# First row of x and two weight tiles in pieces, and five matmuls on zeros ahead of them

### What is the reference?

```python
def _layer(x, p_l, ...):
    xn = _rmsnorm(x, attn_norm_w)
    proj = xn @ w_in
    ...
    hy, q_lat, kv_lat, k_rope = proj[..., :o1], proj[..., o1:o2], proj[..., o2:o3], proj[..., o3:]
    y_hy = _hyena(hy, ...)
    y_mla = _mla(q_lat, kv_lat, k_rope, ...)
    mix = jnp.concatenate([_rmsnorm(y_hy, ...), _rmsnorm(y_mla, ...)], axis=-1)
    x = x + mix @ w_out
    h = _rmsnorm(x, mlp_norm_w) @ w_mlp1
    x = x + jnp.square(jax.nn.relu(h)) @ w_mlp2
    gate = jax.nn.sigmoid(x @ w_ple_gate)
    x = x + gate * _rmsnorm(p_l @ w_ple_proj, ple_norm_w)
    return x
```

### What does the change do?

Row 0 of x is loaded as 512 and 768 columns, and tiles 0 and 1 of the weights as 128 and 896 columns. The first pieces share one semaphore. Row 1 of x is now issued ahead of the weights' second pieces. ScalarE and VectorE split each piece by itself. TensorE takes row 0 by piece: chunk 0 of both tiles, then chunks 1 and 2. Before it, GpSimd zeroes a tile `warm` of 128 x 320, and TensorE runs five fp32 matmuls on it into bank 7, whose content isn't used. The counts of four semaphores are raised to match. The diff, without the semaphores' renumbering:

```diff
--- before.py
+++ after.py
@@ -168,6 +168,7 @@
         raw = [at(f"raw{s}", T, X0 + 5248 + 5120 * s) for s in range(2)]
         fmask = at("fmask", LAGS, X0 + 15488)
         kvb = [at(f"kvb{s}", KVR, 208256 + 640 * s) for s in range(2)]
+        warm = at("warm", 2 * KVR, 208256)
 
 
         KT = at("KT", NH * T, 8192, parts=QK)
@@ -396,23 +397,26 @@
             def rows(k):
 
                 if k >= XRAW:
-                    sp.wait_ge(x_lo, k - XRAW + 1)
-                    sp.wait_ge(x_hi, k - XRAW + 1)
+                    sp.wait_ge(x_lo, k - XRAW + 2)
+                    sp.wait_ge(x_hi, k - XRAW + 2)
                 load(xraw[k % XRAW][:, :], cols(A["xT"], k, T), x_in[k % XRAW])
 
             def tokens(t):
 
                 if 2 <= t < XTOK:
-                    sp.wait_ge(x_lo, t + 2)
+                    sp.wait_ge(x_lo, t + 3)
                 if t >= XTOK:
                     sp.wait_ge(x_sq, t - XTOK + 1)
                 load(xtok[t % XTOK][:, :], A["xtok"][t], slot_in[t % XTOK])
 
             load(prm[:, :], A["prm"], prm_in)
-            rows(0)
-            load(wraw[0][:, :], A["wz"][0], wz_in[0])
-            load(wraw[1][:, :], A["wz"][1], wz_in[1])
+            load(xraw[0][:, 0:BANK], A["xT"][:, 0:BANK], first_in)
+            for i in range(2):
+                load(wraw[i][:, 0:P], A["wz"][i][:, 0:P], first_in)
+            load(xraw[0][:, BANK:], A["xT"][:, BANK:T], x_in[0])
             rows(1)
+            for i in range(2):
+                load(wraw[i][:, P:], A["wz"][i][:, P:], wz_in[i])
             load(feat[:, :], A["feat"], filt_in)
             load(fw1[:, :], A["fw1"], filt_in)
             load(fw2[:, :], A["fw2"], filt_in)
@@ -546,18 +550,39 @@
 
                 for w, x, ready in ((wh, XH, x_hi), (wh, XL, x_lo), (wl, XH, w_lo)):
                     if first and w is wh:
-                        pe.wait_ge(ready, k + 1)
-                    if k == 0:
-                        pe.wait_ge(w_hi if w is wh else w_lo, i + 1)
+                        pe.wait_ge(ready, k + 2)
+                    if k == first:
+                        pe.wait_ge(w_hi if w is wh else w_lo, i + 3)
                     for a, n in CHUNKS:
                         ins = mm(acc(i)[:, a:a + n], cols(w[i % 3], k, P), x[:, k * T + a:k * T + a + n],
                                  start=k == 0 and w is wh and x is XH, stop=k == KD - 1 and w is wl)
                 if last:
                     ins.then_inc(pz_mm, 1)
 
+            def warm_up():
+
+                pe.wait_ge(const_ready, 2)
+                for n in range(5):
+                    mm(bank(7, 2 * KVR), warm[:, 0:P], warm[:, :], start=True, stop=True)
+
+            def first_row():
+
+                for part, chunks in ((1, CHUNKS[0:1]), (2, CHUNKS[1:])):
+                    for i in range(2):
+                        for w, x, ready in ((wh, XH, x_hi), (wh, XL, x_lo), (wl, XH, w_lo)):
+                            if w is wh:
+                                pe.wait_ge(ready, part)
+                            if part == 1:
+                                pe.wait_ge(w_hi if w is wh else w_lo, i + 1)
+                            for a, n in chunks:
+                                mm(acc(i)[:, a:a + n], cols(w[i], 0, P), x[:, a:a + n],
+                                   start=w is wh and x is XH, stop=False)
+
             def shared_first(aside):
 
-                for k in range(KD):
+                first_row()
+                aside[0]()
+                for k in range(1, KD):
                     for i in range(2):
                         products(i, k, True, k == KD - 1)
                     if k in aside:
@@ -952,6 +977,7 @@
                             ins = split_part(r, G_MLP2 + j // 3, j % 3, hidden_pair, (k,), KD * q, 4 * KD - 1)
                         ins.then_inc(ring_used, 1)
 
+            warm_up()
             shared_first({0: lambda: (filter_layer(0, 0), filter_layer(0, 1)), 1: lambda: filter_layer(0, 2)})
             shared(2, {0: lambda: (filter_layer(1, 0), filter_layer(1, 1)), 1: lambda: filter_layer(1, 2),
                        4: lambda: spread_rx(0), 6: lambda: spread_rx(1)})
@@ -1046,6 +1072,17 @@
                 act.wait_ge(x_in[k % XRAW], 16 * (k // XRAW + 1))
                 fn(cols(XH, k, T), xraw[k % XRAW][:, :], ACT.Identity, scale=par("attn_norm", k)).then_inc(x_hi, 1)
 
+            def first_high(part):
+                a, b = ((0, BANK), (BANK, T))[part]
+                act.wait_ge(*((x_in[0], 16) if part else (first_in, 48)))
+                fn(XH[:, a:b], xraw[0][:, a:b], ACT.Identity, scale=par("attn_norm", 0)).then_inc(x_hi, 1)
+
+            def first_split(i, part):
+                a, b = ((0, P), (P, TILE))[part]
+                if part:
+                    act.wait_ge(wz_in[i], 16)
+                fn(wh[i][:, a:b], wraw[i][:, a:b], ACT.Copy).then_inc(w_hi, 1)
+
             def x_square(t):
 
                 x = xtok[t % XTOK][:, :]
@@ -1212,10 +1249,13 @@
             act.wait_ge(const_ready, 1)
             fn(qr[:, :], half[:, 0:2], ACT.Identity)
             act.wait_ge(prm_in, 16)
-            x_high(0)
-            split(0)
-            split(1)
+            first_high(0)
+            first_split(0, 0)
+            first_split(1, 0)
+            first_high(1)
             x_high(1)
+            first_split(0, 1)
+            first_split(1, 1)
             x_high(2)
             filter_turns(0, 0)
             filter_turns(0, 1)
@@ -1383,6 +1423,7 @@
                     ALU.subtract).then_inc(h_lo, 1)
 
             G.memset(half[:, :], -0.5).then_inc(const_ready, 1)
+            G.memset(warm[:, :], 0.0).then_inc(const_ready, 1)
 
             pool.wait_ge(const_ready, 1)
             pool.wait_ge(ms_ready, 1)
@@ -1456,9 +1497,19 @@
                 V_.reciprocal(x, x).then_inc(done, 1)
 
             def x_low(k):
-                dve.wait_ge(x_hi, k + 1)
+                dve.wait_ge(x_hi, k + 2)
                 axpy(cols(XL, k, T), xraw[k % XRAW][:, :], par("attn_norm", k), cols(XH, k, T).bitcast(F32), ALU.subtract
                      ).then_inc(x_lo, 1)
+
+            def first_low(part):
+                a, b = ((0, BANK), (BANK, T))[part]
+                dve.wait_ge(x_hi, part + 1)
+                axpy(XL[:, a:b], xraw[0][:, a:b], par("attn_norm", 0), XH[:, a:b].bitcast(F32), ALU.subtract).then_inc(x_lo, 1)
+
+            def first_weight(i, part):
+                a, b = ((0, P), (P, TILE))[part]
+                dve.wait_ge(w_hi, 2 * part + i + 1)
+                tt(wl[i][:, a:b], wraw[i][:, a:b], wh[i][:, a:b].bitcast(F32), ALU.subtract).then_inc(w_lo, 1)
 
             def argument(layer):
 
@@ -1513,10 +1564,13 @@
             tt(fturn[:, 2:3], par("filt_b2"), fturn[:, 0:1], ALU.mult).then_inc(filt_step, 1)
             dve.wait_ge(filt_step, 3)
             dve.sem_inc(turn_ready, 1)
-            x_low(0)
-            low(0)
-            low(1)
+            first_low(0)
+            first_weight(0, 0)
+            first_weight(1, 0)
+            first_low(1)
             x_low(1)
+            first_weight(0, 1)
+            first_weight(1, 1)
             x_low(2)
             x_low(3)
             argument(0)
```

More of the change, by code:

```diff
@@ L300, in build @@
         y_out = sem("y_out")
-        const_ready = sem("const_ready")
+        const_ready, first_in = sem("const_ready"), sem("first_in")
         turn_ready, filt_mm, filt_lin, filt_arg, filt_sin, hst_ready, filt_step = [
@@ L426, in _ @@
             tokens(1)
-            sp.wait_ge(w_lo, 1)
+            sp.wait_ge(w_lo, 3)
             load(wraw[0][:, :], A["wz"][2], wz_in[0])
@@ L434, in _ @@
                     load(ones[:, :], A["con"][:, P:2 * P], con_in)
-            sp.wait_ge(w_lo, 2)
+            sp.wait_ge(w_lo, 4)
             load(wraw[1][:, :], A["wz"][3], wz_in[1])
@@ L448, in _ @@
             for i in range(4, 2 * CT):
-                sp.wait_ge(w_lo, i - 1)
+                sp.wait_ge(w_lo, i + 1)
                 load(wraw[i % 2][:, :], A["wz"][i], wz_in[i % 2])
@@ L1070, in raw_copy @@
                 if i == 0:
-                    act.wait_ge(x_lo, KD)
+                    act.wait_ge(x_lo, KD + 1)
                 fn(raw[i][:, :], acc(i), ACT.Copy).then_inc(raw_ev, 1)
@@ L1474, in low @@
             def low(i):
-                dve.wait_ge(w_hi, i + 1)
+                dve.wait_ge(w_hi, i + 3)
                 tt(wl[i % 3][:, :], wraw[i % 2][:, :], wh[i % 3][:, :].bitcast(F32), ALU.subtract).then_inc(w_lo, 1)
```

### What does the profiler show before the change?

One profiled execution on the slowest core, in us unless ns is written; L12 is line 12 of the kernel. 1 busy time (PEld: TensorE's weight loads), 2 busy tenths in 40 slices (PEclk: granted clock), 3 DMA queues, 4 the chain that ended last, 5 costly groups with the idle time before them and its releaser, 6 DMA issues. The chain is left out here.

```text
span 515.4 us, 7384 instructions; the slowest of 8 cores (512.8 to 515.4 us)
## 1 busy us (share of the span) xinstructions
PE 475.8 (92%) x2894; PEld 404.4 (78%) x2894; DVE 357.8 (69%) x418; ACT 260.3 (51%) x520; POOL 115.1 (22%) x79
## 2 busy tenths in 40 slices
PE   1999999999999999777687999999999999999996
PEld 1687787888899755434343789999999999999996
DVE  2470788815272469999997557647899987576765
ACT  3596534321145398555654112253666666554653
POOL 0000410000000156678655701011422232000000
PEclk9999999999999999889978999999999999999998
DMA  8989620210060100000000760214986789888811
GB/s 205 331 276 260 188 81 2 92 57 26 1 205 27 61 1 1 1 1 0 2 0 0 198 224 2 79 45 126 315 275 228 263 279 271 269 252 257 243 46 51
DMA packets 19226, 67.48 MB, mean 131 GB/s; under 512 B 2583, under 2 KB 3543, under 8 KB 18936
## 3 DMA queue, kind: packets, MB, share of 16 engines
q1 hardware_dynamic: 19192, 67.01, 41.5%
HBM read 66.35 MB, written 0.66 MB: 130 GB/s over the span
## 5 line engine op out<-in xcount | busy, mean ns | idle before, releaser
L1442 DVE TENSOR_TENSOR wsl<-ring,wsh 128x1024 fp32r<-128x1024 f32 x69 | 90.8, 1338 | 22.6 <-ACT wsh L1209 22.4
L1209 ACT ACTIVATE wsh<-ring 128x1024 fp32r<-128x1024 f32 x69 | 72.9, 1059 | 36.4 <-PE ps L902 36.4
L901 PE MATMUL ps<-xwp,wsh 128*128 128x320 f32 x256 | 66.4, 347 | 0.0
L901 PE MATMUL ps<-hidp,wsh 128*128 128x320 f32 x256 | 66.1, 346 | 0.0
L553 PE MATMUL ps<-XH,wh 128*128 128x512 f32 (+1 forms) x192 | 51.0, 374 | 12.0 <-ACT wh L1059 11.2
L902 PE MATMUL ps<-xwp,wsl 128*128 128x160 f32 x256 | 60.4, 236 | 0.0
L902 PE MATMUL ps<-hidp,wsl 128*128 128x160 f32 x256 | 60.4, 236 | 0.0
L1367 POOL TENSOR_TENSOR Y<-Y,prod 128x512 f32<-128x512 f32 (+1 forms) x30 | 52.2, 1752 | 28.8 <-DVE prod L1442 27.4
L553 PEld LDWEIGHTS ps<-XH,wh 128*128 128x128 f32 x192 | 32.5, 192 | 20.9 <-issue 13.9
L902 PEld LDWEIGHTS ps<-hidp,wsl 128*128 128x128 f32 x256 | 48.9, 191 | 0.0
L553 PE MATMUL ps<-XL,wh 128*128 128x512 f32 (+1 forms) x192 | 48.9, 363 | 0.0
(11 more groups left out here) (239 smaller groups left out, 985.7 us busy)
## 6 DMA issues: line engine op xcount, KB each, us to landing
ring<-ring SPq DMA_DIRECT2D x81, 512.0 KB, 5.6
xraw<-xT SPq DMA_DIRECT2D x8, 640.0 KB, 11.8
xtok<-xtok SPq DMA_DIRECT2D x10, 512.0 KB, 7.5
ring<-wz SPq DMA_DIRECT2D x8, 512.0 KB, 8.8
early<-ring SPq DMA_DIRECT2D x3, 512.0 KB, 6.1
wql<-wql SPq DMA_DIRECT2D x1, 1024.0 KB, 5.5
plew<-plew SPq DMA_DIRECT2D x1, 1024.0 KB, 13.5
fmask<-mask SPq DMA_DIRECT2D x2, 384.0 KB, 13.5
```

Source lines behind the costliest of these rows:

```text
L901: mm(out, cols(wsh[i % SPLIT], k, P), moving, start=k0 + k == 0, stop=k0 + k == last)
L1209: fn(wsh[i % SPLIT][:, :], raw_tile(r)[:, :], ACT.Copy).then_inc(ws_hi, 1)
L1442: return V_.tensor_tensor(out, a, b, op)
```

### What were the times without the change?

| | before |
|---|---|
| time, median of 3 runs | 517.44 us (516.67 to 518.01) |
| the profiled execution's own time | 517.24 us |
| its span, slowest core | 515.4 us |
| spans of the 8 cores | 512.8 to 515.4 us |
| TensorE busy | 475.8 us (92%) |
| VectorE, ScalarE, GpSimd busy | 357.8, 260.3, 115.1 us |
| granted TensorE clock, mean of each core | 0.977 to 0.986 |
| PE busy and DMA share in 5 to 10 us | 0.00 us, 1.00 |
| the same in 10 to 15 us | 3.82 us, 0.99 |
| the same in 30 to 40 us | 10.00 us, 0.80 |
| the same in 40 to 50 us | 10.00 us, 0.98 |
| landing of `xo`, after its issue at 41.49 us | 16.1 us |

### Faster or slower?

Run time went up by 0.74%.

The change made the kernel slower: 521.07 us in the median of 4 runs (520.94 to 521.64) against 517.06 us before (with one run more than in the table above), a ratio of 1.0074 with a 95% interval of 1.0057 to 1.0091. The profiled execution took 521.64 us; its slowest core spans 519.9 us. (In all comparisons here, executions in which one die or both ran slower at a lower clock are left out.)

A forecast was written before the change was run, and what follows sets the result against it. TensorE was taken to set the pace to about 200 us. An earlier start of 4 us plus 3.1 us of pace, cut to 4.3 us at row 2, less 0.5 us, left 3.8 us: 513.6 us, range 511.9 to 516.2.

The forecast's parts named there:

- TensorE sets the pace from its first matmul, and what is taken from the start is carried to the end: From 11.18 to about 200 us TensorE hardly rests, so time taken from the start stays gained unless a load interferes.
- The first pieces land near 6 us at about 300 GB/s, and the first product begins near 7 us: Ahead of row 0: smaller first pieces land near 6 us instead of 8.7, giving a 4 us earlier start.
- The five matmuls bring the clock up, and row 0 then costs 3.1 us less: Before row 0: matmuls on zeros fill about 1 to 7 us, raising TensorE from 1.2 to 2.4 GHz, worth 3.1 us.
- The filter's inputs land around 12 to 13 us, and row 2 can start near 19.9 us: Behind row 0: TensorE waits once for these inputs and remaining weights; row 2 starts about 4.3 us earlier than 24.21 us.
- Half a microsecond is lost near 62 us, behind a copy that waits for a load: Before the second spreading matmul: the RX copy, behind `xo` landed at 57.6 us, has no slack and costs 0.5 us.
- The strongest way to end slower: Behind row 0: the gap lowers TensorE's clock and small packets delay later loads, ending near 519.5 us; chance of slower 0.03.

The follow-up runs named there:

- the five experiments: Changed kernel with four gap matmuls 518.91 us, filter's loads first 517.75, without five matmuls 520.75, weight tiles whole 521.66; kernel before with five matmuls 517.88.

### Why was the prediction wrong?

The forecast was 513.6 us, 0.7% faster, with a range of 511.9 to 516.2 us; it came out 0.7% slower, 521.07 us. **The main cause:** TensorE now starts on a part of row 0, runs out of it, and its granted clock falls from 1.00 to 0.50 (2.4 to 1.2 GHz) for the filter's matmuls and row 1. From the filter's first matmul to row 2 it took 9.38 us in the mean of eight cores, against 6.56 us before, and row 2 starts 3.18 us later; that delay is carried almost unchanged (within 0.2 us) through the remaining 491 us. With four matmuls on zeros put into the gap and every load left alone, the stretch went back to 6.94 us and the time to 518.91 us. With the filter's three loads moved ahead of row 1 and the weights' second pieces, so that there is no gap to fill, the ratio to the kernel before was 0.9996 (0.9971 to 1.0022): the loss is gone, but no gain shows.

The step that failed first is the time at which the filter's inputs land: 12 to 13 us in the forecast, 17.0 us measured, and 15.7 us already in the kernel before. The second is the price of the wait for them, taken as its own length at 2.4 GHz, where it also brought 2.8 us at the lower clock.

The steps of the prediction, one by one:

- *TensorE sets the pace from its first matmul, and what is taken from the start is carried to the end.* It held within 0.6 us, with the other sign. The span less the start of row 2 was 490.9 us before, 491.1 us after and 490.8 to 491.4 us in the five experiments.
- *The first pieces land near 6 us at about 300 GB/s, and the first product begins near 7 us.* It began at 8.23 us in the mean. In 5 to 10 us the DMA was at a full share but moved 182 to 236 GB/s instead of 260 to 318. On core 1 it was 461 packets for 1.01 MB, 2.2 KB each, against 356 for 1.36 MB. With the weight tiles loaded whole again it moved 282 GB/s in the mean, and row 0 began at 8.37 us.
- *The five matmuls bring the clock up, and row 0 then costs 3.1 us less.* This step failed. TensorE was idle again for 1 to 3 us before row 0 and on five of the eight cores waited inside it, and row 0 took 6.9 us in the mean instead of 5.9. With the five matmuls taken out, it took 6.2 us and the kernel 520.75 us; with them alone, in the kernel before, 517.88 us, a ratio of 1.0001.
- *The filter's inputs land around 12 to 13 us, and row 2 can start near 19.9 us.* **Here the sum broke.** On core 1 the filter could start at 18.52 us only, after a wait of 2.93 us, in the mean at 17.06 us. The 12 to 13 us stood on no row of the trace. In the kernel before, the filter waited for these inputs until 15.50 and 15.84 us on the two cores whose row 0 ended first, and over all eight they landed at 15.7 us in the mean, 1.0 us ahead of the end of row 0. By these numbers an earlier row 0 could win about that 1.0 us and no more while the loads kept their order and rate (an estimate). The smaller pieces then put them back to 17.0 us, and row 2's low part from 19.9 to 21.3 us in the mean. And I priced the wait as time lost once, its own length, at a constant 2.4 GHz behind it. The wait cost twice: itself, 1.9 us in the mean (15.16 to 17.06 us), which ate the earlier end of row 0, and 2.8 us of lower clock after it. Row 2 started at 26.44 us in the mean.
- *Half a microsecond is lost near 62 us, behind a copy that waits for a load.* It wasn't: from row 2 to the second spreading matmul it is 38.58 us on core 0 before and after. But row 2 came later here, so this pair doesn't test the term. With the filter's loads moved ahead, where row 2 came 2.0 us earlier, TensorE did wait for that copy, 0.75 and 0.38 us on two of the eight cores. What ScalarE had waited for ahead of it was a tile of the second copy of x, not `xo`, which the forecast named.
- *The strongest way to end slower: the gap behind row 0 drops TensorE to the lower level and the small packets delay the loads, 519.5 us.* In the main that is what happened, 1.6 us dearer; the gap ended with the filter's inputs, which stand behind the weights' second pieces. I had given it 3 chances in 100, while the same text let TensorE wait behind row 0 in its likeliest case. A wait in the forecast was the condition of the rival, and I did not carry its odds over.

Part of the size is the metric. The mean of the eight spans rose by 2.6 us, the slowest by 3.6 us, since the clock falls on some cores for longer than on others.

What stays open: which of the waits ahead of, inside and behind row 0 takes the clock down on a given core, and why it came back after 4 us of work on one core and after more than 11 us on another. What the ordering of the filter's loads would be worth without these falls stays open too. And 518.91 us with the gap filled is still 0.29% above the kernel before, where row 2 of the profiled run is only 0.5 us later; two of the eight cores still lost their clock there. By the means of the profiled runs the spans are 1.1 us longer, of which 0.5 us are there at row 2 and 0.6 us arise behind it; one core waited 1.09 us for the `RX` copy, and the rest isn't separated.

### What carries over to other kernels?

An earlier start of the engine that sets the pace is worth something only if its next inputs are earlier too: read from the trace when each load of its first 20 us lands, and move the whole chain, not the first one. With the next load moved too, this kernel was back at its old time, not ahead of it. Price a new wait of TensorE by what it does to the granted clock behind it as well as by its length, and look at every core, since the slowest one counts and they do not fall alike. Filler matmuls helped where they ended close to the next real one: in the gap they were worth 2.2 us, ahead of a pause of 4 to 6 us nothing.

### What did the runs show of the hardware?

- The clock's return is not a fixed time after work resumes. In the kernel before, core 3 started at 10.30 us and showed the faster pace near 14 us. In the changed kernel with the two weight tiles loaded whole again, core 6 worked without a break from 13.8 us and was at 0.50 up to 25 us, and two other cores likewise.
- The granted clock in the profile can read 1.00 where the pace is the lower one. In the kernel before it shows 1.00 throughout row 0, where three matmuls are busy 1.27 us; in the changed kernel row 1 has the same 1.27 us at a recorded 0.50. The duration of a matmul tells the level where the record doesn't.
- Loading 64 KB of a tile as 128 rows of 512 bytes, twice, and the rest of the two tiles in shorter rows cost about a quarter of the DMA's throughput over 5 us at a full share, 216 against 286 GB/s in the mean of eight cores, and 282 with the two tiles whole and x still in pieces. The Trainium skill speaks of such a cost in "DMA: Bandwidth & Descriptors", section "Why small descriptors are slow (HBM only)": each packet carries a fixed overhead. By that rule the trace agrees in direction in the mean. It does not order the cores: the one at 182 GB/s moved 359 packets of 2.5 KB, the one at 235 GB/s 521 of 2.3 KB. No run here separates the overhead of one packet.
